# Feed-forward products that walk their 512 columns alternately from both halves

## The chip, the cores and the metric

The kernel runs on one core of a Trainium2 chip. The metric is the device time of one execution in microseconds. Before the change it is 3406.18 us, the median of 3 runs (3401.82 to 3408.17). A core has five engines that work side by side and wait for each other through semaphores: TensorE (matrix products, with a weight load ahead of each), VectorE, ScalarE, GpSimd (element-wise work) and SyncE, which issues the transfers.

## The reference

Two blocks of two layers each work on 512 tokens with 1024 channels, in float32. The first block attends to neighbours and to 256 context tokens and convolves. The second has two macaron layers: a feed-forward layer, a mixer (a recurrent one in the first layer, stick-breaking attention in the second), and a second feed-forward layer. The change touches only the four feed-forward layers:

```python
x = x + FFN_HALF * rmsnorm(swiglu(rmsnorm(x, ffn1_pre_g), ffn1_w_in, ffn1_w_out), ffn1_post_g)
x = x + rmsnorm(mixer(rmsnorm(x, mix_pre_g)), mix_post_g)
x = x + FFN_HALF * rmsnorm(swiglu(rmsnorm(x, ffn2_pre_g), ffn2_w_in, ffn2_w_out), ffn2_post_g)
```

`w_in` is 1024 x 5632 (2816 gate columns and 2816 up columns), `w_out` is 2816 x 1024.

## The kernel before

Activations lie with the channels on the 128 partitions and the 512 tokens along the free axis. So a product takes a 128x128 block of a weight as its stationary operand and 512 token columns as its moving operand, and writes a bank of 128x512 float32 values.

Precision comes from a split. Each float32 operand is held as a rounded part `hi` and a rest `lo`, both in the rounded format `float32r`, and `mm3` (line 347) makes three products of one pair of blocks: `w_hi z_hi`, `w_hi z_lo` and `w_lo z_hi`, all into one bank. Line 345 is the one place that issues a product, so nearly every matmul of the trace has this line.

A feed-forward layer (`Ffn`, line 920) works in two halves of 11 channel tiles. In each half a `Project` multiplies the 22 pieces of `w_in` (gate and up by turns), 8 channel tiles deep: 24 matmuls a piece. VectorE scales the result out of the bank, ScalarE takes the silu, VectorE multiplies and splits. Then a `ProjectOut` multiplies the 11 tiles with the 8 pieces of `w_out`: 8 x 11 x 3 = 264 matmuls. The first four pieces of the first half are led together (`lead_pe`, line 645), and the fifth is taken with its `hi` parts first (`hi_first_pe`, line 665); both call `mm` themselves and not `mm3`. A whole layer has 1584 matmuls of 512 columns.

The order of the work is written out by hand, engine by engine. Beside the products, ScalarE rounds the next weight pieces (line 326), VectorE or GpSimd makes their rests (line 336), and SyncE fetches the raw weights ahead. Area.take (line 237) places every tile on a multiple of 32 bytes within its partition (line 241).

Other parts of the kernel use patterns of access that the rows below show. In the attention of the first block, `by_columns` (line 1167) turns a 512-column tile from rows of 64 to columns of 8, so that an eviction writes with steps of 8 elements; `by_rows` (line 1171) is the contiguous order. Line 1370 reads the bank with those steps instead. In the recurrent mixer, `halves` (line 2149) picks every second run of `size` elements of a 128-wide tile, with sizes from 2 to 64, both as the moving operand of products of 64 columns and on VectorE (lines 2806 and 2810). These products are plain float32, and the trace has two matmul records for each of them.

Of the kernel before, what the change touches and what calls it, by code (L numbers as in the profile page):

```python
# [20 lines left out]
DT = D // P  # L21
# [114 lines left out]
class Counts:  # L136
# [18 lines left out]
    def also(self, *event):  # L155
        self.value[event] = self.latest

    def at(self, *event):
        return self.value[event] if self.final else (None, 0)
# [31 lines left out]
def build(nc, ins, out_dram):  # L191
# [6 lines left out]
    with ctx:  # L198
# [129 lines left out]
        def rest_of_weights(q, e, n, more=None, dve=False):  # L328

            while q.w <= ahead(n, more):  # L330
                m = q.w
                q.w += 1
                if order[m][2] and dve == ("ffn" in order[m][0]):
                    hi, lo = split_bufs(m)
                    q.wait_ge(*at("weights hi", m))
                    e.tensor_tensor(lo, raw_of(m), hi.bitcast(f32), SUB).then_inc(  # L336
                        *sig("w_split_dve" if dve else "w_split", "weights", m))
                    also("raw free", m)
# [5 lines left out]
        def mm(e, out, lhsT, rhs, first, stop):  # L344
            return e.matmul(out, lhsT, rhs, start=first, stop=stop, skip_group_check=True)  # L345

        def mm3(e, out, w_hi, w_lo, z_hi, z_lo, first, stop):
            mm(e, out, w_hi, z_hi, first, False)
            mm(e, out, w_hi, z_lo, False, False)
            return mm(e, out, w_lo, z_hi, False, stop)  # L350
# [230 lines left out]
        class Border:  # L581
# [7 lines left out]
            def act(self, q, e, after):  # L589

                first, lead = after.first, after.LEAD
                self.add.act(q, e)
# [10 lines left out]
            def dve(self, q, e, after):  # L603
                for i, (s, j) in enumerate(self.tiles):
                    self.add.dve(q, e, s, j)
                    if i == 0:
                        rest_of_weights(q, e, after.first, after.LEAD - 1, dve=True)
                    if self.unscaled and j:
                        self.norm.dve(q, e, j - 1)
                if self.unscaled:  # L610
                    self.norm.dve(q, e, DT - 1)
                    after.lead_dve(q, e)
                    rest_of_weights(q, e, after.first + after.LEAD + 1, 0, dve=True)
                else:
# [8 lines left out]
        class Project:  # L623


            def __init__(self, names, width, norm, total):
                self.pieces = [piece_no[n] for n in names]
                self.width, self.norm, self.total = width, norm, total
                self.first = Groups.made
                self.behind = {}  # L630
                Groups.made += len(names) * len(spans(total))
# [50 lines left out]
            def pe(self, q, e, behind=None, lead=0):  # L682
                if lead:
                    self.lead_pe(q, e, lead)
                    for m in range(lead):
                        self.mod_pe(q, e, m)
                for m, s, c0, c1, u, out in self.each():
                    if m < lead:
                        continue
                    if lead and m == lead and isinstance(self.norm, Unscaled):  # L690
                        self.hi_first_pe(q, e, m)
                        self.norm.squares.pe(q, e, 0)
                        continue
                    w_hi, w_lo = split_weights(q, self.pieces[m])
                    if u >= 4:
                        q.wait_ge(*at("evicted", u - 4))
                    for k in range(DT):
                        self.norm.hi_ready(q, k, s)
                        self.norm.lo_ready(q, k, s)
                        o = slice(k * self.width, (k + 1) * self.width)  # L700
                        t = mm3(e, out, w_hi[:, o], w_lo[:, o], self.norm.hi(k, c0, c1), self.norm.lo_of(k, c0, c1),
                                k == 0, k == DT - 1)
                    t.then_inc(*sig("projected", "projected", u))
                    also("weights used", self.pieces[m])
                    if behind is not None:
                        behind(q, e, m, s)
                    if c1 == self.total:
                        self.mod_pe(q, e, m)
# [88 lines left out]
        class ProjectOut:  # L797

            def __init__(self, tag, names_of, k_tiles, total, y, squares, ready, add=False, final=True, lead=()):
                self.tag, self.k_tiles, self.total, self.y, self.squares = tag, k_tiles, total, y, squares  # L800
                self.names = [[(piece_no[name, index], n_k) for name, index, n_k in names_of(m)] for m in range(DT)]
                self.ready, self.add, self.final, self.lead = ready, add, final, lead
                self.first = Groups.made
                Groups.made += DT * len(spans(total))

# [10 lines left out]
            def steps(self, q, e):  # L816

                steps = list(self.lead)
                steps += [(m, k) for m in range(DT) for k in range(len(self.k_tiles)) if (m, k) not in self.lead]
                groups, pieces = [m for m, k in steps], [self.piece(m, k)[0] for m, k in steps]  # L820
                for i, (m, k) in enumerate(steps):
                    n, kk = self.piece(m, k)
                    w_hi, w_lo = split_weights(q, n)
                    z_hi, z_lo = self.k_tiles[k]
                    r, w = z_hi.shape[0], slice(kk * P, (kk + 1) * P)
                    first, stop = m not in groups[:i], m not in groups[i + 1:]
                    for s, (c0, c1) in enumerate(spans(self.total)):
                        u = self.group(m, s)
                        if first and u >= 4:
                            q.wait_ge(*at("evicted", u - 4))  # L830
                        self.ready(q, k)
                        t = mm3(e, banks[u % 4][:, 0:c1 - c0], w_hi[0:r, w], w_lo[0:r, w], z_hi[:, c0:c1],
                                z_lo[:, c0:c1], first, stop)
                        if stop:
                            t.then_inc(*sig("projected", "projected", u))
                    if n not in pieces[i + 1:]:
                        if not stop:
                            t.then_inc(*sig("projected"))
                        also("weights used", n)
                    yield  # L840
# [78 lines left out]

        class Ffn:  # L920
            LEAD = 4

            def __init__(self, name, f, x_event):
                self.name, self.f = name, f
                self.tag = name
                place = Area()
                n_half = FT // 2
                self.a_hi, self.a_lo = place.take(n_half, T, dtype=f32r), place.take(n_half, T, dtype=f32r)
                self.sg, self.a = ([place.take(T) for _ in range(2)] for _ in range(2))
                self.norm = Unscaled(name, lambda j: col(name + "_pre", j), x_event, Area(pre_at))  # L930
                self.add = AddNormed(name, T, lambda j, s: half_g[:, f, j:j + 1], y_sb, Area(post_at))
                self.halves = []
                for half in range(2):
                    project = Project([(name + "_w_in", half * FT + c) for c in range(FT)], P, self.norm, T)
                    out = ProjectOut(
                        name, lambda m, half=half: [(name + f"_w_out{half}", 2 * m, FFN_K[0]),
                                                    (name + f"_w_out{half}", 2 * m + 1, FFN_K[1])],
                        [(self.a_hi[:, k, :], self.a_lo[:, k, :]) for k in range(n_half)], T, y_sb, self.add.squares,
                        lambda q, k, half=half: q.wait_ge(*at(name, "a", half, k)), add=(half == 1), final=(half == 1))
                    self.halves.append((project, out))  # L940
                self.first = self.halves[0][0].pieces[0]

# [3 lines left out]
            def lead_dve(self, q, e):  # L946
                for m, s, c0, c1, u, bank in itertools.islice(self.halves[0][0].each(), self.LEAD):
                    q.wait_ge(*at("projected", u))
# [3 lines left out]
            def pe(self, q, e):  # L952
                for half, (project, out) in enumerate(self.halves):
                    project.pe(q, e, lead=0 if half else self.LEAD)
                    out.pe(q, e)
# [18 lines left out]
            def dve(self, q, e):  # L974
                for half, (project, out) in enumerate(self.halves):
                    self.norm.scaled(q)
                    for m, s, c0, c1, u, bank in project.each():
                        rest_of_weights(q, e, project.pieces[m], dve=True)
                        j = m // 2
                        sg, a = self.sg[j % 2], self.a[j % 2]  # L980
                        lead = not half and m < self.LEAD
                        q.wait_ge(*at("evicted" if lead else "projected", u))
# [2494 lines left out]
```

## Time and profile before

| | |
|---|---|
| median of 3 runs | 3406.18 us |
| the profiled execution, first to last instruction | 3407.2 us |
| instructions | 40024 |
| TensorE matmul busy | 3203.2 us, 16252 records |
| weight load busy | 2527.6 us |
| VectorE, ScalarE, GpSimd busy | 1675.6, 1212.0, 715.3 us |
| mean granted TensorE clock | 0.979 |
| mean HBM traffic | 76 GB/s |

The page gives no longer time for the profiled execution than its span; it lies inside the range of the timed runs. Busy time is the union of an engine's instructions. A matmul's record lasts until its results are out of the array, longer than the distance to the next matmul's start, so the pace of a stream is read from a stretch and its count, not from the mean of one.

### The profile page before, as it was taken

To read this page: it belongs to the slowest core of one execution; us is meant where nothing else is said; L and a number is where in the kernel's file an instruction comes from. 1 tells how busy PE (TensorE), PEld (TensorE's weight loads), DVE (VectorE), ACT (ScalarE), POOL (GpSimd) and SP (SyncE) were. 2 spreads that over 40 slices of the span, in tenths; PEclk is the share of its full clock that TensorE was granted. 3 is DMA by queue.
4 is the path that set the end of the run, shared out by engine and by line. 5 is a ranking of instruction groups with operands and counts; after the bars stand their busy time and mean duration, and the time that the engine had idled before them with its cause. 6 is when DMAs were issued, how large, how long until landed. Compare 5 with 4: busy or idle time off the path is not lost.

```text
span 3407.2 us, 40024 instructions
## 1 busy us (share of the span) xinstructions
PE 3203.2 (94%) x16252; PEld 2527.6 (74%) x16252; DVE 1675.6 (49%) x2558; ACT 1212.0 (36%) x2068; POOL 715.3 (21%) x518
## 2 busy tenths in 40 slices
PE   6999988899988999989899999999999999999998
PEld 4777766677866788867788778887888776578886
DVE  2155555415764634457655553446444525564344
ACT  3242165434264322233344332224222325542222
POOL 3204312331513100046332300001000343230000
PEclk9999999999999999999899999999999999999999
DMA  5303210121102233222000133222232231022322
GB/s 225 118 20 115 88 41 24 49 97 47 56 28 78 81 93 105 88 89 93 19 7 1 50 103 108 93 93 87 87 105 87 81 111 38 1 87 93 107 86 80
DMA packets 77575, 260.55 MB, mean 76 GB/s; under 512 B 8400, under 2 KB 9552, under 8 KB 76240
## 3 DMA queue, kind: packets, MB, share of 16 engines
q1 hardware_dynamic: 76528, 253.28, 22.6%
q0 software_dynamic: 864, 4.72, 0.4%
q8 instruction: 129, 2.11, 0.3%
q14 instruction: 54, 0.44, 0.0%
HBM read 255.87 MB, written 2.10 MB: 76 GB/s over the span
## 4 chain that ended last, share of the span: by engine, by line
PE 86%; DVE 7%; ACT 4%; POOL 1%; issue 1%; DMA 1%; SPq 0%; ACTq 0%; DVEq 0%; POOLq 0%
PE banks L345 85%; PE banks L354 1%; POOL w_lo L336 1%; DVE area L576 1%; DVE x_lat L579 1%; DMA area<-in_w_mod 1%; DVE small L1778 0%; DVE area L1722 0%; DVE area L1760 0%; ACT area L434 0%; POOL w_late L336 0%; ACT area L437 0%; ACT w_hi L326 0%; POOL area L410 0%; DVE area L494 0%
## 5 line engine op out<-in xcount | busy, mean ns | idle before, releaser
L345 PE MATMUL banks<-area,w_hi 128*128 128x512 f32 (+4 forms) x5896 | 1770.5, 383 | 24.0 <-POOL w_lo L336 8.1
L345 PEld LDWEIGHTS banks<-area,w_hi 128*128 128x128 f32 (+2 forms) x5896 | 1078.8, 188 | 288.4 <-issue 24.2
L345 PE MATMUL banks<-area,w_lo 128*128 128x512 f32 (+4 forms) x2948 | 1120.2, 381 | 0.0
L345 PEld LDWEIGHTS banks<-area,w_lo 128*128 128x128 f32 (+2 forms) x2948 | 554.8, 188 | 119.1
L345 PE MATMUL banks<-area,w_late 128*128 128x512 f32 (+2 forms) x2316 | 579.1, 399 | 28.8 <-ACT area L532 14.8
L326 ACT ACTIVATE w_hi<-w_raw 128x1024 fp32r<-128x1024 f32 (+2 forms) x361 | 349.5, 971 | 544.9 <-PE banks L345 413.4
L345 PEld LDWEIGHTS banks<-area,w_late 128*128 128x128 f32 (+1 forms) x2316 | 434.6, 190 | 146.3 <-ACT area L532 18.1
L345 PE MATMUL banks<-area,area 128*128 128x64 f32 (+10 forms) x3896 | 468.6, 326 | 71.7 <-DMA area<-in_w_mod 17.5
L345 PEld LDWEIGHTS banks<-area,area 128*128 128x128 f32 (+4 forms) x3896 | 384.0, 183 | 157.7 <-issue 71.9
L410 POOL TENSOR_TENSOR area<-area,area 128x512 f32<-128x512 f32 (+1 forms) x102 | 139.6, 1371 | 1475.2 <-ACT area L395 1473.4
L336 POOL TENSOR_TENSOR w_lo<-w_raw,w_hi 128x1024 fp32r<-128x1024 f32 (+1 forms) x133 | 308.7, 2323 | 455.4 <-ACT w_hi L326 455.4
L336 DVE TENSOR_TENSOR w_lo<-w_raw,w_hi 128x1024 fp32r<-128x1024 f32 (+1 forms) x228 | 263.2, 1155 | 158.7 <-ACT w_hi L326 158.7
L969 ACT ACTIVATE area<-area 128x512 fp32r<-128x512 f32 x88 | 55.6, 632 | 417.7 <-DVE area L1000 417.7
L326 ACT ACTIVATE w_late<-w_raw 128x1024 fp32r<-128x1024 f32 (+2 forms) x103 | 100.9, 979 | 235.9 <-PE banks L345 232.8
L345 PE MATMUL banks<-area,const 128*128 128x512 f32 (+4 forms) x422 | 149.2, 500 | 28.4 <-POOL area L410 8.2
L997 DVE TENSOR_TENSOR area<-banks,area 128x512 f32<-128x512 f32 x80 | 55.2, 691 | 239.1 <-PE banks L345 239.1
L1722 DVE SCALAR_TENSOR_TENSOR area<-area,par,area 128x783 f32<-128x783 f32 (+1 forms) x120 | 149.1, 1302 | 0.0
L862 DVE COPY area<-banks 128x512 f32<-128x512 f32 x72 | 46.9, 661 | 195.4 <-PE banks L345 179.1
L345 PEld LDWEIGHTS banks<-area,const 128*128 128x128 f32 (+3 forms) x422 | 69.4, 193 | 80.5 <-issue 33.7
L336 DVE TENSOR_TENSOR w_late<-w_raw,w_late 128x1024 fp32r<-128x1024 f32 (+1 forms) x76 | 86.1, 1133 | 85.4 <-ACT w_late L326 85.4
L989 DVE TENSOR_TENSOR area<-banks,area 128x512 f32<-128x512 f32 x80 | 55.3, 691 | 105.0 <-PE banks L345 105.0
L354 PE MATMUL banks<-const,area 128*128 128x128 f32 (+1 forms) x438 | 72.3, 284 | 33.9 <-DVE area L1772 21.4
(236 smaller groups left out, 2274.6 us busy)
## 6 DMA issues: line engine op xcount, KB each, us to landing
w_raw<-in_l_ffn_w_in SPq DMA_DIRECT2D x176, 512.0 KB, 3.2
w_raw<-in_l_ffn_w_out SPq DMA_DIRECT2D x128, 384.0 KB, 3.1
w_raw<-in_w_in SPq DMA_DIRECT2D x66, 512.0 KB, 3.5
w_raw<-in_w_mod SPq DMA_DIRECT2D x32, 512.0 KB, 5.4
w_raw<-in_w_qkv SPq DMA_DIRECT2D x24, 512.0 KB, 3.2
w_raw<-in_l_w_in SPq DMA_DIRECT2D x22, 512.0 KB, 3.3
w_raw<-in_w_out SPq DMA_DIRECT2D x32, 320.0 KB, 2.9
area<-in_w_mod SPq DMA_DIRECT2D x8, 1024.0 KB, 16.6
```

Of the source, the lines that this page charges most:

```text
L326: e.activation(split_bufs(m)[0], raw_of(m), ACT.Copy).then_inc(*sig("w_rounded", "weights hi", m))
L336: e.tensor_tensor(lo, raw_of(m), hi.bitcast(f32), SUB).then_inc(*sig("w_split_dve" if dve else "w_split", "weights", m))
L345: return e.matmul(out, lhsT, rhs, start=first, stop=stop, skip_group_check=True)
L354: return e.transpose(out, in_, ident[0:k, 0:k])
L410: e.tensor_tensor(a, a, self.slot_of(s, j)[:, 0:c1 - c0], ADD).then_inc(*sig("squares_added", *self.tag, "added", s, j))
L576: e.scalar_tensor_tensor(y, y, self.gain(j, s), self.squares.rs[:, c0:c1], MUL, MUL).then_inc(*sig("post_step", self.tag, "step", s, j))
L579: e.tensor_tensor(x, x, y, ADD).then_inc(*sig("x_new", self.tag, "x", s, j))
L862: e.tensor_copy(yy, b).then_inc(*sig("evicted_dve", "evicted", u))
L969: e.activation(self.a_hi[:, j, :], a, ACT.Copy).then_inc(*sig("a_hi", self.tag, "a hi", half, j))
L989: e.tensor_tensor(sg, bank, self.norm.rs, MUL).then_inc(*sig("evicted_dve", "evicted", u))
L997: e.tensor_tensor(a, bank, self.norm.rs, MUL).then_inc(*sig("evicted_dve", "evicted", u))
L1722: e.scalar_tensor_tensor(yy, uu, w, yy, MUL, ADD).then_inc(*sig("taps", self.tag, "tap", m, k))
```

## The change

`mm3` gets a parameter `run`. With it, the output bank and both moving operands are seen as `p a h b`: `h` is the half of the tile (256 columns each), `b` a run of `run` neighbouring columns, `a` the number of the run. The product then takes one run of the first half, the same run of the second half, the next run of the first half, and so on. Output and operand are seen alike, so every column still meets its own place. The run is 2 for `l0_ffn1`, 4 for `l0_ffn2`, 16 for `l1_ffn1` and 64 for `l1_ffn2`. Every other `Project` and `ProjectOut` keeps `run = None`, which leaves the operands as they are, and so do `lead_pe` and `hi_first_pe`, which don't call `mm3`.

```diff
+        def in_turns(v, run):
+
+            return v.rearrange("p (h a b) -> p a h b", h=2, b=run) if run else v
+
-        def mm3(e, out, w_hi, w_lo, z_hi, z_lo, first, stop):
+        def mm3(e, out, w_hi, w_lo, z_hi, z_lo, first, stop, run=None):
+            out, z_hi, z_lo = (in_turns(v, run) for v in (out, z_hi, z_lo))
             mm(e, out, w_hi, z_hi, first, False)
             mm(e, out, w_hi, z_lo, False, False)
             return mm(e, out, w_lo, z_hi, False, stop)
...
                         t = mm3(e, out, w_hi[:, o], w_lo[:, o], self.norm.hi(k, c0, c1), self.norm.lo_of(k, c0, c1),
-                                k == 0, k == DT - 1)
+                                k == 0, k == DT - 1, self.run)
...
                         t = mm3(e, banks[u % 4][:, 0:c1 - c0], w_hi[0:r, w], w_lo[0:r, w], z_hi[:, c0:c1],
-                                z_lo[:, c0:c1], first, stop)
+                                z_lo[:, c0:c1], first, stop, self.run)
...
         class Ffn:
             LEAD = 4
+            RUN = (2, 4, 16, 64)
...
+                    project.run = out.run = self.RUN[f]
```

## Rows read from the trace of the kernel before

**Rows 1.** The page: busy time of TensorE and VectorE, and the chain that ended last.

```profile
PE 3203.2 (94%) x16252; PEld 2527.6 (74%) x16252; DVE 1675.6 (49%) x2558; ACT 1212.0 (36%) x2068; POOL 715.3 (21%) x518
...
PE banks L345 85%; PE banks L354 1%; POOL w_lo L336 1%; DVE area L576 1%; DVE x_lat L579 1%; DMA area<-in_w_mod 1%; DVE small L1778 0%; DVE area L1722 0%; DVE area L1760 0%; ACT area L434 0%; POOL w_late L336 0%; ACT area L437 0%; ACT w_hi L326 0%; POOL area L410 0%; DVE area L494 0%
```

**Rows 2.** The chain in order of time (start us, us, what), its four longest pieces.

```profile
1142.08 328.57 PE banks L345 x1407
...
1971.44 336.27 PE banks L345 x1440
...
2354.41 328.57 PE banks L345 x1407
...
3053.32 336.28 PE banks L345 x1440
```

**Rows 3.** Stretches: length, busy us (x instructions) of each engine, clock, DMA share, GB/s.

```profile
1142.08:1470.65 328.57, 328.57 (x1408) 264.00 (x1409) 144.04 (x166) 93.24 (x118) 7.43 (x5) 1.00 0.31 100
...
3053.32:3389.60 336.28, 336.28 (x1441) 270.14 (x1442) 145.13 (x167) 92.80 (x118) 7.74 (x6) 1.00 0.29 93
```

**Rows 4.** TensorE's waits in 1142.08 to 1470.65: total us, times, longest.

```profile
PE banks L345 <- DVE w_late L336: 1.8, 1, 1.8
```

**Rows 5.** The chain in order of time, pieces of 512 and of 256 columns.

```profile
894.68 5.59 PE banks L345 x24
900.48 2.81 PE banks L345 x24
```

**Rows 6.** TensorE in order of time at 428; and its groups from 814 to 914.

```profile
428.34 1.88 PE L345 MATMUL banks<-area,const 128*128 128x512 f32 x4
...
L345 PE MATMUL banks<-area,const 128*128 128x512 f32 x8 | 4.1, 591 | 0.0
```

**Rows 7.** Groups by form, 40 to 1100 us: count, busy us, mean ns, idle before.

```profile
L1277 ACT ACTIVATE area<-banks 128x512 f32<-128x512 f32 x27 | 16.1, 597 | 53.2 <-PE banks L345 53.2
...
L1695 ACT ACTIVATE area<-banks 128x256 f32<-128x256 f32 x40 | 15.2, 380 | 3.0 <-PE banks L354 3.0
...
L1255 ACT ACTIVATE area<-banks 128x512 f32<-128x512 f32 x6 | 6.8, 1136 | 10.7 <-PE banks L345 10.7
...
L1279 DVE COPY area<-banks 128x512 f32<-128x512 f32 x27 | 18.6, 689 | 13.8 <-PE banks L345 13.6
...
L1306 DVE TENSOR_SCALAR area<-banks 128x512 f32<-128x512 f32 x6 | 7.1, 1182 | 47.0 <-PE banks L345 47.0
...
L1370 DVE TENSOR_TENSOR area<-banks,area 128x512 f32<-128x512 f32 x6 | 4.1, 691 | 8.2 <-PE banks L345 8.2
```

**Rows 8.** VectorE lines 2806, 2810 (ns min/median/max), and a contiguous 128x256 group.

```profile
L2806 DVE TENSOR_TENSOR area<-area,banks x40: 389/421/423, 1661.2 to 1856.0; 128x256 f32<-128x256 f32 x40
...
L2810 DVE TENSOR_TENSOR area<-area,banks x48: 405/420/422, 1661.5 to 1860.4; 128x256 f32<-128x256 f32 x48
...
L1373 DVE TENSOR_TENSOR area<-banks,area 128x256 f32<-128x256 f32 x3 | 1.3, 425 | 3.7 <-PE banks L345 3.7
```

**Rows 9.** 1714.33 to 1717.90 (level of size 2): TensorE groups by form, and the stretch.

```profile
L345 PE MATMUL banks<-area,area 128*128 128x64 f32 x32 | 3.7, 273 | 0.0
...
1714.33:1717.90 3.57, 3.57 (x34) 3.57 (x33) 1.88 (x5) 1.12 (x2) 1.86 (x2) 1.00 0.02 5
```

More of the change, by code:

```diff
@@ L628, in __init__ @@
                 self.width, self.norm, self.total = width, norm, total
+                self.run = None
                 self.first = Groups.made
@@ L802, in __init__ @@
                 self.ready, self.add, self.final, self.lead = ready, add, final, lead
+                self.run = None
                 self.first = Groups.made
```

## The prediction

> **What bounds the kernel now.** I read the busy shares and the chain of waits first, to see whose time the end follows [rows 1]. TensorE is busy for 94% of the span, and 85% of the chain that ended last is line 345, the one line that every product goes through. The chain in order of time shows where the change lies: four long pieces in which nothing but matmuls stands, 328.57 us for 1407, 336.27 for 1440, 328.57 for 1407 and 336.28 for 1440 [rows 2]. They are the bodies of the four feed-forward layers. The table of stretches says what else runs there: in the first one TensorE is busy for 328.57 of 328.57 us at granted clock 1.00 (the 2.4 GHz level), VectorE for 144.04, ScalarE for 93.24, GpSimd for 7.43, the DMA engines for 0.31 of their time [rows 3]. TensorE waits once there, 1.8 us, for a split weight [rows 4]. So each nanosecond added to a matmul of these layers goes to the end of the kernel, and nothing stands beside it that could hide it.
>
> **What changes.** No instruction, wait or transfer is added, removed or moved. Only the order in which a product walks its 512 columns changes, equally for the read (moving) side in SBUF and for the output bank. Changed per layer: first half 22 pieces less the 4 led and the one taken hi-first, 17 x 24 = 408; second half 22 x 24 = 528; the two output products 2 x 8 x 11 x 3 = 528. Sum 1464 of the layer's 1584, 5856 in four layers. The two halves of a tile are 256 columns (1024 bytes) apart, and line 241 starts every tile on a multiple of 32 bytes, so runs of 4 and more begin and end on multiples of 16 bytes.
>
> **What one costs now.** 328.57 / 1407 = 233.5 ns from start to start. Is that the clock? 512 columns at 2.4 GHz are 213.3 ns, so 20 are over. Two neighbouring pieces of the chain separate a fixed cost from one per column: 24 products of 512 columns take 5.59 us, 24 of 256 take 2.81 [rows 5], that is 232.9 and 117.1 ns: it halves with the columns. So this stream goes at 0.456 ns a column (1.09 clocks), with next to nothing fixed. The plain fp32 products don't show it: four of 512 columns last 1.88 us together, one 0.591 to its end [rows 6], so (1.88 - 0.591) / 3 = 430 ns apart, two clocks a column (0.839 ns). Their stream asks for a new column half as often. What slows the rounded products is then most likely the supply of the moving operand, 4 bytes each 0.456 ns.
>
> **What a jump costs.** No product of this size jumps now. The nearest rows:
> - ScalarE and VectorE evictions of 128x512. Contiguous ones take 597 ns (line 1277) and 689 (line 1279). With writes that go to a new place, 32 bytes on, with every element they take 1136 (line 1255) and 1182 (line 1306) [rows 7]. ScalarE's own pace is (597 - 380) / 256 = 0.85 ns an element, VectorE's (689 - 425) / 256 = 1.03 [rows 7, 8]; with the extra 539 / 512 = 1.05 and 493 / 512 = 0.96 one visit to a new place costs some 1.90 and 1.99 ns. TensorE in sequence moves 4.2 and 4.4 columns in that time: its excess over the clock looks as if it, too, were held to one visit for every 4 columns (16 bytes), at 4 x 0.456 = 1.82 ns. A read of the PSUM bank that steps 8 columns costs VectorE nothing (line 1370, 691) [rows 7].
> - VectorE over runs of 2 to 32 elements in SBUF, read and written: 389 to 423 ns over all 88 of them, the contiguous 128x256 one 425 [rows 8]. A run of 2 takes VectorE 2.06 ns, longer than a visit, so the visit is hidden there.
> - TensorE over 64 columns in runs of 2 (level 1 of the even mixer): 32 of them in 3.57 us, 111.6 ns each, with the weight loads busy all of these 3.57 us [rows 9]. They are plain fp32, two clocks a column, so 64 columns would need 54 ns. That bounds a run of 2 at 111.6 / 32 = 3.5 ns from above, and below that the weight load hides it.
> No row has TensorE write a bank in short runs.
>
> I take it that the supply is counted in visits to such a piece of 4 columns, at 1.82 ns. Then runs of 4, 16 and 64 make 128 visits, as the sequence does now, and cost nothing. Runs of 2 come back to each piece twice, 256 visits: 256 x 1.82 = 467 ns, 233.5 more than now. **Sum:** layer 0 (the first feed-forward layer) 1464 x 233.5 ns = +341.8 us; the other three 0; the 1.8 us wait in it may go, not counted. The profiled span is 3407.2 us and the median of the runs 3406.18, so they agree within 1 us: 3406.2 + 341.8 = 3748. Bounds of the run-2 term: nothing (an element or 8 bytes is the unit, or VectorE's row carries over) up to 2.00 ns a visit (VectorE's, rounded), 512 - 233.5 = 278.5 ns, +407.7 us, 3814. With a visit at 1.67 ns, the clock's own 4 columns, it would be 427 ns, +283 us, 3689. I take TensorE's own row, the middle. The jump terms of 4, 16 and 64 I put at 0; their upper ends are in the rivals.
>
> Against this speaks the Trainium skill, "SBUF — State Buffer", section "Specifications (TRN2)": 16-byte lines need at least two hits per line for full bandwidth. A run of 2 makes just two hits; by that rule layer 0 costs nothing and the sum is 3406. VectorE's rows agree with it; whether it holds for a stream of a column each 0.456 ns no row shows. The Trainium skill, "Advanced Engine Details and Errata", section "Memory Cachelines", says of PSUM that any non-contiguous pattern slows matmuls significantly, but also that pairs of elements should be contiguous for best throughput. By its first half all four layers grow, by its second none; VectorE's read of a bank in steps of 8 columns cost nothing, and TensorE's writes are in no row.
>
> **Rivals.**
> 1. *Nothing moves* (not slower), 3406. The unit of supply is 8 bytes or an element, and the excess of 0.039 ns a column is something else of the rounded format. For: VectorE's runs of 2; all runs are aligned pairs. Against: single-element visits cost two engines 1.9 to 2.0 ns, so near to 1.82. It decides if a run of 2 is delivered within 0.912 ns.
> 2. *Each jump costs a beat* of 0.456 ns, wherever it leads: 256, 128, 32 and 8 jumps a matmul, 1464 x 0.456 = 0.668 us a jump: +171, +85, +21, +5 = +283, 3689. For: the address now never wraps. Against: VectorE's wraps are free.
> 3. *Runs of 4 double too*, as the pieces of both halves fall on one bank of the memory, or are fetched in twos: +342 twice, 4090. No row for it.
> 4. *The bank's writes are the bound* and every short or long run doubles a product: 5856 x 233.5 ns = +1367, 4773. Runs of 64 make that unlikely.
> 5. *Faster*: the excess comes from walking one stretch in sequence, and alternating ends it. 233.5 falls to the plain fp32 pace of half of 430, 215 ns: 18.5 x 5856 = -108 us, 3298. It decides if successive pieces get into each other's way; nothing in the rows says so.
>
> **Chances.** Forecast 0.42 (own range 3689 to 3815); rival 1 0.32; rival 2 0.08; rival 3 0.06; rival 4 0.04; rival 5 0.03; a part of the doubling, in layer 0 alone, 0.05. Range 3396 to 3815: it holds the forecast, rivals 1 and 2 and the partial case, 0.87; 3, 4 and 5 are left out. Changes within 0.2% (7 us) can't be told from none here. Faster 0.03, same 0.32, slower 0.65.
>
> **What would show it.** In the changed kernel's chain the first long piece (1407 matmuls) would last some 656 us, 466 ns each, and the other three 328 to 336 as now. Equal pieces show rival 1; a series falling by halves (350, 292, 248, 237 ns a matmul) rival 2; two doubled pieces rival 3; four rival 4. VectorE and ScalarE should have unchanged means in all layers, and longer idle times behind TensorE in the first. The prediction is wrong if the first piece stays under 300 ns a matmul or if a layer with runs of 4 or more moves by over 2%.

## The result, and the profile after

The changed kernel takes 3579.89 us (median of 4 runs, 3573.95 to 3583.82), the kernel before 3407.18 us beside it (4 runs, 3401.82 to 3410.80). The ratio is 1.0502, with a 95% interval of 1.0490 to 1.0514. So the change costs 172.7 us. The profiled execution spans 3572.2 us, 165.0 more than the 3407.2 of before.

The page of the changed kernel, busy time by engine, against [rows 1]:

```profile
PE 3375.7 (94%) x16252; PEld 2540.0 (71%) x16252; DVE 1676.3 (47%) x2558; ACT 1214.4 (34%) x2068; POOL 715.0 (20%) x518
```

TensorE is busy for 172.5 us more with the same 16252 records. VectorE, ScalarE and GpSimd did what they did before, to within 3 us. Some pieces of its chain in order of time, the four layers among them, against [rows 2]:

```profile
812.02 79.35 PE banks L345 x392
...
1124.27 485.83 PE banks L345 x1492
...
1714.37 45.52 PE banks L345 x184
...
2099.13 365.09 PE banks L345 x1440
...
2511.20 337.96 PE banks L345 x1407
...
2890.90 80.38 PE banks L345 x340
...
3218.35 336.27 PE banks L345 x1440
```

The same pieces in the kernel before, in which 814.90, 1583.50 and 2724.20 are pieces that the change does not touch:

```profile
814.90 79.34 PE banks L345 x392
...
1142.08 328.57 PE banks L345 x1407
...
1583.50 45.51 PE banks L345 x184
...
2724.20 80.38 PE banks L345 x340
```

They serve as marks. The changed kernel is 2.9 us early at the first one (812.02 against 814.90), ahead of every change, then 130.9 late, then 166.7, and 165.0 at the end. Layer 0 therefore costs 133.8 us, layers 1 and 2 with the rest of the first mixer 35.8, layer 3 and the second mixer -1.7.

The table of stretches divides the 35.8. Its columns are the stretch, its length, busy us (x instructions) of TensorE's matmuls, its weight loads, VectorE, ScalarE and GpSimd, then the granted clock, the DMA share and GB/s. Layers 1 and 2 together (from 1971.44 in the kernel before, from 2099.13 in the changed one), before and after:

```profile
1971.44:2724.20 752.76, 740.35 (x3132) 588.58 (x3132) 353.89 (x402) 226.10 (x293) 45.32 (x28) 0.99 0.29 94
...
2099.13:2890.90 791.77, 779.12 (x3132) 596.16 (x3133) 354.46 (x402) 228.57 (x293) 45.30 (x28) 0.99 0.27 89
```

The end of the first mixer, which the change does not touch, before and after:

```profile
1864.55:1971.44 106.89, 98.17 (x436) 76.74 (x436) 50.29 (x65) 38.27 (x54) 28.95 (x17) 0.92 0.15 50
...
1997.15:2099.13 101.98, 93.47 (x437) 71.49 (x437) 50.43 (x65) 38.37 (x54) 29.39 (x17) 0.98 0.15 52
```

So layers 1 and 2 cost 39.0 us, and 4.9 us came back at the end of the mixer, where the granted clock was 0.98 in place of 0.92. The mixer's other part is 1.7 us longer, which makes the 35.8.

The paces come from the same table. I took 300 us inside each layer. There is one weight load for each product, so 300 us divided by the number of weight loads is the distance from product to product, to within about half a nanosecond. The kernel before:

```profile
1145.00:1445.00 300.00, 300.00 (x1287) 241.03 (x1286) 133.38 (x154) 84.78 (x107) 2.58 (x2) 1.00 0.30 97
```

The changed kernel, the four layers in order:

```profile
1200.00:1500.00 300.00, 300.00 (x920) 180.05 (x919) 91.95 (x106) 56.12 (x70) 0.00 (x0) 1.00 0.21 67
2110.00:2410.00 300.00, 300.00 (x1186) 223.83 (x1185) 120.65 (x140) 77.33 (x95) 0.00 (x0) 1.00 0.27 88
2520.00:2820.00 300.00, 300.00 (x1252) 237.50 (x1251) 127.61 (x148) 80.87 (x103) 2.35 (x2) 1.00 0.29 93
3230.00:3530.00 300.00, 300.00 (x1288) 240.94 (x1287) 129.66 (x150) 82.28 (x104) 3.87 (x3) 1.00 0.30 97
```

Before, a product takes 300 / 1286 = 233.3 ns. After, runs of 2 take 326.4 ns, runs of 4 253.2, runs of 16 239.8, runs of 64 233.1. The clock is 1.00 in all of them (the 2.4 GHz level), TensorE is busy for 300.00 of 300.00 us, and every other engine has more idle time. With 1464 changed products a layer the sum is 1464 x (93.1 + 19.9 + 6.5 + 0) ns = 136.3 + 29.1 + 9.5 = 174.9 us. The timed runs give 172.7. In the profiled pair the layers give 133.8 + 39.0 = 172.8, and the whole 165.0: the 7.8 us between them lie in parts that the change does not touch, 2.9 ahead of the first change and 4.9 in the mixer stretch above (the 1.7 us of the two mixers cancel).

### The profile page after: what moved, and what is told of

It reads as the page before. It is cut to its first block, busy times and chain, and to the rows that moved or that the text cites. A ratio compares the mean times of both kernels' runs of the same rounds, so it can differ in the third digit from the quotient of the medians.

```text
span 3572.2 us, 40024 instructions
## 1 busy us (share of the span) xinstructions
PE 3375.7 (94%) x16252; PEld 2540.0 (71%) x16252; DVE 1676.3 (47%) x2558; ACT 1214.4 (34%) x2068; POOL 715.0 (20%) x518
## 4 chain that ended last, share of the span: by engine, by line
PE 87%; DVE 6%; ACT 3%; issue 1%; POOL 1%; DMA 1%; SPq 0%; ACTq 0%; DVEq 0%; POOLq 0%
PE banks L345 86%; PE banks L359 1%; DVE area L581 1%; POOL w_lo L336 1%; DVE x_lat L584 1%; DMA area<-in_w_mod 0%; DVE small L1787 0%; DVE area L1731 0%; DVE area L1769 0%; ACT area L439 0%; ACT area L442 0%; DVE area L499 0%; ACT w_hi L326 0%; DVE area L1781 0%; DVE area L543 0%
## 5 line engine op out<-in xcount | busy, mean ns | idle before, releaser
L345 PE MATMUL banks<-area,w_hi 128*128 128x512 f32 (+4 forms) x5896 | 1863.9, 400 | 23.7 <-POOL w_lo L336 8.2
L345 PE MATMUL banks<-area,w_lo 128*128 128x512 f32 (+4 forms) x2948 | 1170.0, 398 | 0.0
L345 PE MATMUL banks<-area,w_late 128*128 128x512 f32 (+2 forms) x2316 | 620.7, 419 | 27.6 <-ACT area L537 14.8
```

## The experiments

In all of them layers 0 to 3 can be set apart, so each kernel gives four paces. They are collected here. "Halves, 2" means runs of 2 taken in turn from two halves. In e1, e2 and e7 to e10 the products read other columns than they should, or write them to other places, so their outputs are not the reference's and only their times are used.

| kernel | layer 0 | layer 1 | layer 2 | layer 3 |
|---|---|---|---|---|
| changed | halves, 2: 326.4 | halves, 4: 253.2 | halves, 16: 239.8 | halves, 64: 233.1 |
| e1, reads only | 326.4 | 253.4 | 239.8 | 233.1 |
| e2, writes only | 233.1 | 233.1 | 233.3 | 233.3 |
| e3, reversed | 64: 233.1 | 16: 239.8 | 4: 253.2 | 2: 326.4 |
| e4 | quarters, 2: 446.4 | halves, 8: 243.1 | halves, 32: 239.8 | halves, 128: 233.1 |
| e5 | 2, step 4: 453.2 | 4, step 8: 233.3 | 2, step 8: 460.8 | 16, step 32: 240.0 |
| e6 | quarters, 4: 268.6 | quarters, 16: 233.3 | eighths, 2: 486.2 | eighths, 8: 233.1 |
| e7, repeats | 4 columns: 215.7 | 8: 215.7 | 256: 233.1 | 64: 233.3 |
| e8, bfloat16 | sequence: 215.8 | halves, 8: 215.8 | halves, 4: 226.6 | halves, 2: 271.0 |
| e9, streams of 2 | two, 4 apart: 218.2 | three, 128 apart: 376.4 | two, 252: 326.4 | two, 64: 326.4 |
| e10, streams of 4 | 4 apart: 216.5 | 32: 243.3 | 128: 246.5 | 252: 243.1 |

**Which side pays.** The first pair takes one side of the change each.

```diff
-            return v.rearrange("p (h a b) -> p a h b", h=2, b=run) if run else v
+            return v.rearrange("p (h a b) -> p a h b", h=run[0], b=run[1]) if run else v
...
-            out, z_hi, z_lo = (in_turns(v, run) for v in (out, z_hi, z_lo))
+            read, write = run or (None, None)
+            out, z_hi, z_lo = in_turns(out, write), in_turns(z_hi, read), in_turns(z_lo, read)
...
-            RUN = (2, 4, 16, 64)
+            RUN = (((2, 2), None), ((2, 4), None), ((2, 16), None), ((2, 64), None))    # e1: reads
+            RUN = ((None, (2, 2)), (None, (2, 4)), (None, (2, 16)), (None, (2, 64)))    # e2: writes
```

A layer now has one pair (number of parts, run) for the reads and one for the bank.

> Only the moving operands are walked in turns (runs of 2, 4, 16, 64 in the four feed-forward layers); the bank is written in sequence, so the token columns of these products are permuted and the output is not the reference's. The changed kernel took 326.7, 253.2, 240.0 and 233.3 ns from one product to the next. Theory A (the supply from SBUF pays for the jumps): the same four paces, span about 3572 us. Theory B (the bank's write side pays): 233.4 in all four, span about 3407. Theory C (each side pays a part and the slower one is seen): 326.7 in one of e1 and e2 for the runs of 2, perhaps the other one for the runs of 4 or 16.

> Only the output bank is walked in turns (runs of 2, 4, 16, 64); the moving operands are read in sequence, so the token columns are permuted and the output is not the reference's. Theory A (supply from SBUF): 233.4 ns a product in all four layers, span about 3407 us. Theory B (write side): 326.7, 253.2, 240.0, 233.3 and a span of about 3572. If both sides pay and add up, e1 and e2 together make the excesses 93, 20, 7, 0 ns.

e1, the stretches of layers 0 and 1:

```profile
1200.00:1500.00 300.00, 300.00 (x920) 180.03 (x919) 92.00 (x106) 56.12 (x70) 0.00 (x0) 1.00 0.21 67
2110.00:2410.00 300.00, 300.00 (x1185) 223.78 (x1184) 121.17 (x141) 77.63 (x95) 0.00 (x0) 1.00 0.27 88
```

e2, the same layers:

```profile
1150.00:1450.00 300.00, 300.00 (x1288) 240.94 (x1287) 131.69 (x153) 83.24 (x105) 2.59 (x2) 1.00 0.30 98
1975.00:2275.00 300.00, 300.00 (x1288) 240.94 (x1287) 131.92 (x153) 83.29 (x105) 2.60 (x2) 1.00 0.30 98
```

With the reads alone in turns the four paces are those of the change (span 3572.4 us), with the writes alone all four are the sequence's (span 3408.5). The reads pay all of it. Writing a bank in jumps, in runs down to 2, costs nothing at this pace. That is against the first half of what the Trainium skill says in "Advanced Engine Details and Errata", section "Memory Cachelines" (any non-contiguous PSUM pattern slows matmuls significantly), and in line with its second (pairs of elements contiguous for best throughput).

**Run or layer.** e3 reverses the lengths, on both sides: 64, 16, 4 and 2.

> Both sides in turns, the run lengths of the layers reversed: 64, 16, 4, 2. If the length of the run is the cause: 233.3, 240.0, 253.2, 326.7 ns a product in layers 0 to 3, a span within 5 us of 3572. If something of the layer or its tiles' places is: the old order of paces stays, or other values come out.

```profile
1141.47 328.58 PE banks L345 x1407
...
1964.93 345.88 PE banks L345 x1440
...
2357.59 356.72 PE banks L345 x1407
...
3069.82 485.82 PE banks L345 x1492
```

That is its chain. The long pieces follow the lengths, layer 3 now has 485.82 us for 1492, which layer 0 had. Span 3573.3 us. The length of the run decides, and nothing of the layer or of its tiles' places.

**One price for a jump, or pieces.** e4 takes other lengths, e5 and e6 other numbers of parts and so other steps. The edit is that of e1 with both sides alike:

```diff
-            RUN = (2, 4, 16, 64)
+            RUN = (((4, 2), (4, 2)), ((2, 8), (2, 8)), ((2, 32), (2, 32)), ((2, 128), (2, 128)))         # e4
+            RUN = (((128, 2), (128, 2)), ((64, 4), (64, 4)), ((64, 2), (64, 2)), ((16, 16), (16, 16)))   # e5
+            RUN = (((4, 4), (4, 4)), ((4, 16), (4, 16)), ((8, 2), (8, 2)), ((8, 8), (8, 8)))             # e6
```

> Both sides in turns, other lengths: layer 0 runs of 2 taken from four quarters in turn (128 columns apart), layers 1 to 3 runs of 8, 32 and 128 from the two halves. If a jump has one price (0.36 ns by the runs of 2): 326.7, 256, 239, 235 ns. If the price comes with the supply in pieces and its place: runs of 8 between 240 and 253, runs of 32 between 233 and 240, runs of 128 at 233.4, and the quarters differ from 326.7 when the distance between neighbours in time counts.

> Both sides in turns, but the next run lies close by: layer 0 runs of 2, the next 4 columns on (128 of them, then the rest the same way), layer 1 runs of 4 with 8 columns between their starts, layer 2 runs of 2 with 8, layer 3 runs of 16 with 32. Theory P (the memory is read in pieces of 4 columns, a visit to a piece other than the last costs some 1.75 ns, as the 447 ns of runs of 2 from four quarters in e4 say for 256 visits): 447, 233, 447 and 233 ns. Theory D (it is the far jump of 128 or 256 columns that costs, the quarters cost more since more of their jumps are new): near 233 in all. Theory W (wider pieces of 8 columns are fetched): 233 to 250 in layer 0, twice the sequence in layer 1 (467), four times in layer 2, 240 in layer 3.

> Both sides in turns: layer 0 runs of 4 from four quarters, layer 1 runs of 16 from four, layer 2 runs of 2 from eight eighths, layer 3 runs of 8 from eight. From two halves runs of 4, 8 and 16 took 253, 242 and 240 ns, runs of 2 327, and from four quarters runs of 2 447. Theory P (visits to pieces of 4 columns, and a small store that two sources share and four do not): layer 0 as from halves or little over (253 to 260), layer 1 240, layer 2 447, layer 3 242. Theory D (distance): layers 0 and 2 well above, 64 columns apart another price than 128. Theory W (pieces of 8 columns): layer 0 447, layer 2 over 800, layers 1 and 3 240.

e4, layer 0 (runs of 2 from four quarters):

```profile
1200.00:1500.00 300.00, 300.00 (x673) 138.96 (x672) 64.94 (x76) 40.52 (x50) 0.00 (x0) 1.00 0.16 51
```

e5, layers 0, 1 and 2 (runs of 2 with step 4, runs of 4 with step 8, runs of 2 with step 8):

```profile
1200.00:1500.00 300.00, 300.00 (x663) 138.34 (x662) 63.79 (x73) 39.39 (x50) 0.00 (x0) 1.00 0.16 51
2300.00:2600.00 300.00, 300.00 (x1287) 241.73 (x1286) 131.18 (x152) 83.72 (x106) 3.73 (x3) 1.00 0.30 97
2700.00:3000.00 300.00, 300.00 (x652) 135.50 (x651) 62.85 (x73) 38.76 (x48) 0.00 (x0) 1.00 0.15 49
```

e6, layers 0 and 2 (runs of 4 from quarters, runs of 2 from eighths):

```profile
1150.00:1450.00 300.00, 300.00 (x1117) 214.20 (x1117) 114.16 (x133) 70.89 (x88) 0.00 (x0) 1.00 0.26 84
2450.00:2750.00 300.00, 300.00 (x618) 129.18 (x617) 60.20 (x70) 37.94 (x46) 0.00 (x0) 1.00 0.14 46
```

A jump has no price of its own. e5 makes 127 jumps in layer 1 and costs nothing (233.3 ns), and the far and near runs of 2 are alike (446.4 from quarters, 453.2 and 460.8 from nearby). The memory is read in pieces of 4 columns: wherever a run of 2 takes half a piece and comes back to it only after three or more others, a product costs 446 to 486 ns, which over 256 visits is 1.74 to 1.90 ns each. The sequence with its 128 visits costs 233.3 / 128 = 1.82 each. Pieces of 8 columns (theory W) are out, since e5's layers 1 and 2 would then have been 467 and over 900.

The small costs of runs of 4, 8, 16 and 32 from halves (20, 10, 6.5, 6.5 ns) don't go by the number of jumps, and with four or eight parts runs of 16 and 8 cost nothing (e6, 233.3 and 233.1), but runs of 4 from quarters cost 35, and runs of 16 with step 32 cost 6.7 (e5). Theory P had 253 to 260, 240, 447 and 242 ns for e6, and the measured 268.6, 233.3, 486.2 and 233.1 match none of these. I have no rule for them.

**Is the pace of the sequence a supply?** e7 reads a few columns again and again, e8 takes 2-byte columns (of the constants, with the bytes of the identity tile as weight).

```diff
+            return v[:, 0:run].rearrange("p (a b) -> p a b", a=1).broadcast_to((v.shape[0], T // run, run)) if run else v   # e7
...
+            z_hi, z_lo = in_turns(z_hi, run), in_turns(z_lo, run)      # e7
...
+            RUN = (4, 8, 256, 64)                                      # e7
```

```diff
+            if run is not None:
+                w_hi = w_lo = ident.bitcast(mybir.dt.bfloat16)[:, 0:P]                         # e8
+                z_hi = z_lo = in_turns(const[:, 0:256].bitcast(mybir.dt.bfloat16), run)        # e8
...
+            RUN = (0, 8, 4, 2)                                                                 # e8
```

> The moving operand is a few columns read again and again, so the output is not the reference's: layer 0 reads 4 columns 128 times, layer 1 8 columns 64 times, layer 2 256 columns twice, layer 3 64 columns 8 times; the bank is written in sequence. If the excess of the sequence over the clock (233.4 against 213.3 ns) comes from fetching pieces of SBUF, a product that stays in one piece of 4 columns goes at 214 to 216 ns in layer 0; if it belongs to the rounded format in TensorE, 233.4 in all four. Layers 1 to 3: 233 to 242 when each return to the start costs like a jump of the halves.

> The products of mm3 in the feed-forward layers read 512 bfloat16 columns of the constants with a bfloat16 identity block as weight, so the output is not the reference's: layer 0 in sequence, layers 1 to 3 in turns from two halves in runs of 8 (16 bytes), 4 (8 bytes) and 2 (4 bytes). If bytes from SBUF set the 0.456 ns of the rounded format: 214 to 216 ns in sequence. If what counts is visits per 16 bytes: runs of 8 columns at 216 or little over (64 visits, long apart), runs of 4 near it, since a visit per 1.67 ns is wanted as in the rounded sequence, runs of 2 at 327. If jumps count in columns, whatever their bytes: 242, 253 and 327 less the 20 ns of excess.

e7, layers 0, 1 and 2 (4 columns 128 times, 8 columns 64 times, 256 columns twice):

```profile
1143.00:1443.00 300.00, 300.00 (x1392) 263.15 (x1391) 143.44 (x166) 91.77 (x117) 5.07 (x4) 1.00 0.33 107
1950.00:2250.00 300.00, 300.00 (x1392) 261.52 (x1391) 143.09 (x165) 92.18 (x117) 6.33 (x5) 1.00 0.32 107
2320.00:2620.00 300.00, 300.00 (x1288) 241.23 (x1287) 128.78 (x148) 81.71 (x104) 3.87 (x3) 1.00 0.29 96
```

e8, layers 0 and 3 (in sequence, and in runs of 2 from halves):

```profile
1143.00:1443.00 300.00, 300.00 (x1392) 136.00 (x1390) 142.69 (x165) 92.27 (x118) 5.07 (x4) 1.00 0.32 107
3010.00:3310.00 300.00, 300.00 (x1108) 108.37 (x1107) 112.50 (x130) 69.41 (x88) 0.00 (x0) 1.00 0.24 81
```

The rounded format with all else equal goes at 215.7 ns a product when it stays in one piece, so the 17.6 ns over that in the sequence (233.3) come with the fetches of the moving operand from SBUF. With 2-byte columns, half the bytes, the sequence goes at 215.8. In layer 3 of e7, 64 columns read 8 times, a piece is read again after fifteen others, and the pace is the sequence's (233.3).

The kernel before can rule out that the weight loads, of which each product has one, take this time from the reads. Here are its pieces of 512 and of 256 columns [rows 5] in the table of stretches:

```profile
894.68:900.27 5.59, 5.59 (x27) 4.46 (x26) 5.49 (x5) 0.93 (x1) 2.64 (x1) 1.00 0.18 30
900.48:903.29 2.81, 2.81 (x27) 2.81 (x26) 2.77 (x5) 0.42 (x1) 0.00 (x0) 1.00 0.26 105
```

With 256 columns there are twice as many weight loads for the same columns, and they are busy all the time (2.81 of 2.81 us). Yet a column costs the same, 0.457 ns against 0.455. The excess goes with the columns read and not with the weight loads.

The Trainium skill, "TensorE: Matmul & The Clock Gate", section "Back-to-back issue gap", gives 512 columns at 2.4 GHz plus 2.5 ns, 215.8 ns, for a single product. Here whole streams go at that pace where the supply doesn't bind (215.7 and 215.8). For a sustained stream of products with their weight loads the same section gives about 131 ns; no stream here comes near it, and the measurement decides.

For bfloat16 runs of 2 my expectation was 307 to 327 ns, and it is 271.0; runs of 4 I had near 216, and they take 226.6.

**What is kept.** Halves with runs of 2 stood out at 326.4, well below the 447 to 486 of the others. They return to a piece after one other. e9 and e10 vary the number of streams and their distance (reads only). A layer's entry is the run, the number of streams and the columns from one stream's start to the next.

```diff
-            return v.rearrange("p (h a b) -> p a h b", h=2, b=run) if run else v
+            if not run:
+                return v
+            b, n, far = run
+            return bass.AP(v.tensor, v.offset, [v.ap[0], [b, T // (n * b)], [far, n], [1, b]])
...
+            out = out[:, 0:T // (run[0] * run[1]) * run[0] * run[1]] if run else out
+            z_hi, z_lo = in_turns(z_hi, run), in_turns(z_lo, run)
...
+            RUN = ((2, 2, 4), (2, 3, 128), (2, 2, 252), (2, 2, 64))    # e9
+            RUN = ((4, 2, 4), (4, 2, 32), (4, 2, 128), (4, 2, 252))    # e10
```

> Only the reads change, runs of 2 taken in turn from streams that start some columns apart and each go on in sequence; the output is not the reference's. Layer 0: two streams 4 columns apart (the next piece), layer 1: three streams 128 apart (510 columns in all), layer 2: two 252 apart, layer 3: two 64 apart. Theory K (the last two pieces are kept, a return over one other piece is cheap, a return over two or three is a new fetch): 327 or less in layer 0, about 446 in layer 1, 327 in layers 2 and 3. Theory D (the distance decides, 256 columns being a lucky one): layers 2 and 3 between 327 and 450 and different, layer 1 no more than its distance of 128 gives.

> Only the reads change, runs of 4 (whole pieces) from two streams 4, 32, 128 and 252 columns apart in layers 0 to 3; the output is not the reference's. From two halves 256 apart the runs of 4 took 253 ns, in near steps 233. If the 20 ns come from the two streams lying on the same place of some memory pattern: 252 (63 pieces, an odd number) differs from 128 and 256, perhaps 233. If they are the price of a jump as such: 253 in all four. If nearness helps: layer 0 233, rising with the distance.

e9, the four layers:

```profile
1143.00:1443.00 300.00, 300.00 (x1375) 257.91 (x1375) 141.60 (x163) 90.22 (x115) 5.12 (x4) 1.00 0.31 106
2000.00:2300.00 300.00, 300.00 (x798) 161.34 (x797) 78.22 (x90) 48.20 (x60) 0.00 (x0) 1.00 0.18 61
2600.00:2900.00 300.00, 300.00 (x920) 179.05 (x919) 91.95 (x106) 56.13 (x70) 0.00 (x0) 1.00 0.20 68
3450.00:3750.00 300.00, 300.00 (x920) 179.98 (x919) 92.11 (x107) 56.46 (x72) 0.00 (x0) 1.00 0.20 66
```

Both theories miss a part. The distance plays no part from 64 to 256 columns (326.4 each time), so theory D falls. Theory K had three streams at 446, and they take 376.4. Take the first visits as those of the sequence (233.3 ns for 128) and put the rest on the returns, as an estimate: over one other piece a return costs (326.4 - 233.3) / 128 = 0.73 ns, over two (376.4 - 235.1) / 126 = 1.12 (129 first visits and 126 returns in 510 columns), over three (446.4 - 233.3) / 128 = 1.66, over seven 1.98. By the same split it is 1.78 over sixty-three others and 1.72 over 127 (e5, layers 2 and 0), about the 1.82 of a first visit. So it grows step by step up to seven, and a store of just two pieces would have jumped from two to three streams.

With streams 4 columns apart (e9, layer 0) the 255 jumps leave the pace at 218.2 ns. So 255 jumps and 256 runs of 2 by themselves cost at most the 2.5 ns over 215.7. Whether returns between neighbouring pieces are cheaper than others this layer can't show: it reads just 65 different pieces, and 65 x 1.82 + 128 x 0.73 = 212 ns, which is under the 215.7 of a product that waits for no fetch. The same holds for the 8 columns repeated in e7, with 2 first visits and 126 returns (96 ns by the same prices).

The split doesn't carry over to 2-byte columns. Runs of 4 from halves make 64 first visits and 64 returns (e8, layer 2), by the split 163 ns and so hidden, and they take 226.6, 10.8 more than the sequence. How the memory does this I can't say from these runs. Whole pieces from two streams cost 10, 13, 10 and 20 ns over the sequence at distances of 32, 128, 252 (e10) and 256 columns (the change): the distance plays a small part there, without a rule that I could see. In layer 0 of e10 the two streams overlap and read 65 pieces, so its 216.5 says nothing of nearness.

**The parts, timed.** e11 has runs of 64 in all layers, e12 the runs of 2 in layer 0 alone.

```diff
-            RUN = (2, 4, 16, 64)
+            RUN = (64, 64, 64, 64)         # e11
+            RUN = (2, None, None, None)    # e12
```

> The change with runs of 64 in all four layers. If only visits to pieces cost, a jump at the end of 16 whole pieces is nothing: 233.4 ns a product everywhere, and a ratio to before within 0.998 to 1.002 (3400 to 3414 us). If non-contiguous patterns cost something as such (their set-up, a third dimension): 5856 products times some ns, each ns 5.9 us.

> The change in layer 0 alone, runs of 2. The share of this layer: 1464 x (326.7 - 233.4) ns = 136.6 us, less about 2 us of waits that the slower products give back, so 3538 to 3546 us, ratio 1.039 to 1.041. My forecast before the result had 342 us here. If the four layers influence each other (clock, transfers), it misses that by over 10 us.

e11 takes 3407.95 us (10 runs), ratio 1.0002, interval 0.9993 to 1.0012. A walk with a third dimension and eight runs a product costs 5856 products nothing that can be measured. e12 takes 3538.95 us (4 runs), ratio 1.0389, interval 1.0371 to 1.0406, that is 131.6 us for layer 0, where the product counts say 136.3. A part of the gap is the clock: e12's four runs have a mean granted clock of 0.981 to 0.982, most runs of the kernel before beside it 0.978 or 0.979. Its three at 0.981 and 0.982 took 3401.96 to 3404.43, and from their median of 3404.37 the layer costs 134.6 us. Another part is a wait. The kernel before shows one wait of 1.8 us in this layer [rows 4]; in the changed kernel the stretch 1124.27 to 1610.10 has this one:

```profile
PE banks L345 <- ACT w_hi L326: 0.5, 1, 0.5
```

The kernel before has that short wait too, ahead of 1142.08, so the 1.8 us have gone: the slower products leave the split weight time to be ready.

No walk brought a product of 512 rounded columns below the sequence: all of them that came under 233 ns (e7, e9, e10 in their first layers) read fewer pieces than the product needs. So no version here beats the kernel before.

## Why the prediction was right, and where it was wrong

**What held.** TensorE's time in these layers is the kernel's: what the products lost came out at the end (174.9 us by the paces, 172.7 timed). The excess of the sequence over the clock is the supply of the moving operand; this was an inference from two engines' evictions [rows 7] and is now shown (e7, e8). The unit is a piece of 4 columns at 1.82 ns a visit in sequence; half pieces to which the walk returns after three or more others cost 1.74 to 1.90 a visit (e4 to e6), and 467 ns, my figure for 256 full visits, lies among the 446 to 486 measured. The banks' writes cost nothing. Layer 0 takes most of it and runs of 64 none.

**What failed, in the order of its weight.** The step "Runs of 2 come back to each piece twice, 256 visits: 256 x 1.82 = 467 ns" charged a return as a first visit. A return after one other piece costs 0.73 ns and not 1.82. The term is 93.1 ns a product in place of 233.5, 136.3 us in place of 341.8 (131.6 when timed alone). That a return follows after a single other piece could be seen from the walk: A, B, A, B. I had asked how many visits there are and not how long ago the piece was last read.

The step "runs of 4, 16 and 64 ... cost nothing" held for 64 alone. Runs of 4 cost 19.9 ns (29.1 us), runs of 16 6.5 (9.5 us). These 38.6 us I had in no term of the forecast, and their cause is open. The prediction's own sign of being wrong, "a layer with runs of 4 or more moves by over 2%", came true twice: by pace layer 1 is 8.5% slower and layer 2 2.8%. Its other sign, a first piece under 300 ns a matmul, did not (326.4).

So the forecast time of 3748 missed by 168 us, with the sign and the place right and the mechanism right but for the price of a return. The measured 3580 is outside the forecast's own bounds of 3689 to 3815. It is inside the wide range of 3396 to 3815 only because that range was drawn to hold rivals too, so there is luck in it. It lies in the case of "a part of the doubling, in layer 0 alone", which I had given 0.05, with the small terms on top.

**The rivals.** *Nothing moves* is out by 5%. *Each jump costs a beat* had a series falling by halves (117, 58, 15, 4 ns); measured were 93, 20, 6.5, 0, which can look like it from afar, and its sum of 283 us was nearer than mine. It was e5 and e9 that refuted it: 127 jumps between whole pieces at 233.3 ns, and 255 between half ones at 218.2 when they are neighbours, where 255 beats of 0.456 ns would have added 116. *Runs of 4 double too* and *the bank's writes* did not occur. *Faster* did not occur: alternating in runs of 64 or 128 leaves the excess as it was (233.1 ns), and it goes (215.7 ns) only when a product reads a few pieces over and over.

**The rules weighed there.** The Trainium skill's two hits per line ("SBUF — State Buffer", "Specifications (TRN2)") would have given 3406 for this stream. VectorE's 2.06 ns for a run of 2 fits it [rows 8] (the prediction has these as runs of 2 to 32, but those of line 2810 go up to 64, and nothing rests on it); TensorE takes 0.91 ns for two columns, and the same two hits cost about twice the sequence's time when the piece isn't revisited soon (453.2 and 460.8 ns, e5). The measurement decides: for a stream of 4-byte columns at this pace even four hits leave a product 8% over the 215.7 ns.

## What to carry to other kernels

For a moving operand of rounded 4-byte columns, count the 16-byte pieces that a walk visits, at about 1.8 ns each, beside the columns at 0.42 ns (215.7 / 512): the larger sum sets the pace. Whole pieces in the orders tried here cost 0 to 35 ns on top of 233, half pieces up to about double the time, and a return soon after is cheaper than one later. For 2-byte columns the runs give no such price (e8). A hidden limit shows in the trace before anything is changed, if the pace of a full stretch is compared with the clock and with a stretch of half the columns.

## What was not expected of the hardware

- A product of 512 rounded columns is bound by SBUF reads even in sequence: 233.3 ns against 215.7 when it reads one piece over and over.
- A return to a piece costs, by the estimate above, 0.73, 1.12, 1.66 and 1.98 ns after one, two, three and seven others. For one other it is the same at 64, 252 and 256 columns.
- Whole runs of 4, 8, 16 and 32 from two halves cost 20, 10, 6.5 and 6.5 ns a product, and of 8 from eighths and of 16 from quarters none.
- The matmul's record grows with the supply: its mean is 503 ns for runs of 2 (the group of line 345 in 1200 to 1500), as the row below shows, where it was 395. Its end is modelled and not observed, so this shows only that the record can't be taken for the pace.

```profile
L345 PE MATMUL banks<-area,w_hi 128*128 128x512 f32 x453 | 188.0, 503 | 0.0
```
